# The residual parked in DRAM while the experts run, and the second expert's gate and up weights loaded into its place

**Trace summary.** The page is one execution under the profiler, slowest core; times in us unless marked ns, Lnnn a source line. Parts: engine busy times, 40 slices in busy tenths (PEclk is TensorE's granted clock), DMA queues, the critical chain, the costliest instruction groups (busy, mean ns, idle before and its releaser), DMA issues.

```text
span 1249.6 us, 18051 instructions
## 1 busy us (share of the span) xinstructions
PE 1209.1 (97%) x6256; PEld 1009.4 (81%) x6256; DVE 922.5 (74%) x950; ACT 709.0 (57%) x876; POOL 408.0 (33%) x399
## 2 busy tenths in 40 slices
PE   7999998999999999899999999999999999999998
PEld 6887987788778888578888888888888888886886
DVE  4222876677793325689999999999999999987452
ACT  4322315565562113467777777787778777765221
POOL 2110017655150000234355435543454445432000
PEclk9999999999999999899999999999999999999999
DMA  6995211111263211399999999999999999985521
GB/s 232 297 272 156 67 40 63 68 37 39 96 215 114 84 59 64 110 350 387 391 381 371 385 369 364 387 372 384 387 392 390 405 395 402 379 335 203 169 99 53
DMA packets 81409, 305.01 MB, mean 244 GB/s; under 512 B 32306, under 2 KB 35074, under 8 KB 53584
## 3 DMA queue, kind: packets, MB, share of 16 engines
q1 hardware_dynamic: 71136, 286.50, 62.4%
q0 software_dynamic: 10224, 17.85, 3.8%
HBM read 281.70 MB, written 42.13 MB: 259 GB/s over the span
## 4 chain that ended last, share of the span: by engine, by line
PE 57%; DVE 1%; ACT 1%; issue 0%; DVEq 0%; ACTq 0%
PE ps L490 17%; PE ps L492 17%; PE ps L491 17%; PE ps L2009 4%; PE ps L2016 1%; PE ps L2383 1%; PE ps L2308 1%; ACT whl L1392 0%; ACT mem L1345 0%; DVE whl L458 0%; DVE mem L1954 0%; DVE mem L1953 0%; ACT mem L1347 0%; DVE ahl L455 0%; PE ps L2032 0%
## 5 line engine op out<-in xcount | busy, mean ns | idle before, releaser
L455 DVE TENSOR_TENSOR whl<-mem,whl 128x2048 fp32r<-128x2048 f32 x203 | 464.0, 2288 | 27.5 <-ACT whl L1282 20.2
L490 PE MATMUL ps<-whl,ahl 128*128 128x512 f32 x1136 | 448.1, 394 | 1.3 <-ACT mem L1141 0.8
L492 PE MATMUL ps<-whl,ahl 128*128 128x512 f32 x1136 | 436.6, 384 | 0.0
L491 PE MATMUL ps<-whl,ahl 128*128 128x512 f32 x1136 | 435.8, 384 | 0.0
L1282 ACT ACTIVATE whl<-mem 128x2048 fp32r<-128x2048 f32 x198 | 379.9, 1919 | 95.8 <-PE ps L492 95.4
L490 PEld LDWEIGHTS ps<-whl,ahl 128*128 128x128 f32 x1136 | 214.6, 189 | 43.5 <-issue 3.5
L492 PEld LDWEIGHTS ps<-whl,ahl 128*128 128x128 f32 x1136 | 213.5, 188 | 43.0
L491 PEld LDWEIGHTS ps<-whl,ahl 128*128 128x128 f32 x1136 | 214.3, 189 | 38.9
L977 POOL DMA_INDIRECT y_rows<-mem x35 | 94.6, 2704 | 290.3 <-DVE mem L1888 284.7
L1064 ACT ACTIVATE mem<-mem 128x1024 bf16<-128x1024 f32 (+1 forms) x45 | 39.7, 882 | 149.1 <-DVE mem L1793 97.4
L972 POOL DMA_INDIRECT mem<-h_rows,mem x36 | 101.1, 2809 | 43.6 <-POOL mem L1021 30.0
(11 more groups left out here) (245 smaller groups left out, 1312.8 us busy)
## 6 DMA issues: line engine op xcount, KB each, us to landing
mem<-in_w_e_gate SPq DMA_DIRECT2D x66, 1024.0 KB, 7.4
mem<-in_w_e_up SPq DMA_DIRECT2D x66, 1024.0 KB, 7.2
mem<-in_w_e_down SPq DMA_DIRECT2D x66, 1024.0 KB, 8.0
x_parts<-ahl SPq DMA_DIRECT2D x9, 1024.0 KB, 7.9
ahl<-x_parts SPq DMA_DIRECT2D x9, 1024.0 KB, 4.8
mem<-in_x_prompt SPq DMA_DIRECT2D x16, 512.0 KB, 4.2
mem<-y_rows SPq DMA_DIRECT2D x14, 512.0 KB, 5.8
mem<-in_w_in SPq DMA_DIRECT2D x4, 1024.0 KB, 11.1
```

The costliest lines, as they stand in the source:

```text
L455: return which.tensor_tensor(out, full, hi.bitcast(F32), ALU.subtract)
L490: nc.tensor.matmul(out, act_hi, whl[:, 0, w_at], start=first, stop=False)
L491: nc.tensor.matmul(out, act_hi, whl[:, 1, w_at], start=False, stop=False)
L492: return nc.tensor.matmul(out, act_lo, whl[:, 0, w_at], start=False, stop=last)
```

**Starting point.**

| | before |
|---|---|
| median of 3 runs | 1250.52 us (1248.83 to 1251.94) |
| profiled execution | 1251.41 us, span 1249.6 us, mean granted clock 0.996 |
| busy share of the span | PE 97%, VectorE 74%, ScalarE 57%, GpSimd 33% |
| 440 to 460 us, out-projection | PE busy 20.00 of 20 us, DMA share 0.15 |
| 540 to 560 us, first expert blocks | PE busy 17.79 of 20 us, DMA share 0.93 |
| 800 to 900 us, expert blocks | PE busy 100.00 of 100 us, VectorE 96.39, DMA share 0.99 |
| 1115 to 1120 us, after the last gate and up | PE busy 4.36 of 5 us, DMA share 0.74 |
| 1120 to 1125 us | PE busy 5.00 of 5 us, DMA share 0.23, 89 GB/s |
| 1125 to 1130 us | PE busy 5.00 of 5 us, DMA share 0.03, 6 GB/s |

**Computes.**

```python
# 1024 prompt rows and 64 sample rows, width 1024, fp32
mixed = concat([rms_norm(o_attn), rms_norm(c)]) @ w_out      # the out-projection
x = x + mixed                                                # the residual
h = rms_norm(x, g_ffn)
idx, wts = hier_route(h, ...)                                # 2 of 32 experts for each row
x = x + moe_ffn(h, idx, wts, w_e_gate, w_e_up, w_e_down)     # (silu(h w_g) * (h w_u)) w_d
gate = sigmoid(rms_norm(x, g_ple) @ w_ple_gate)              # the last stage
return x + gate * (p @ w_ple_proj)
```

**Modification.** While the residual of each tile is made in the out-projection, it is also stored to a new DRAM tensor `residual_rows` (eight tiles of 512 KB). When two tiles are stored, their place in `R` takes one chunk of expert 1's gate and up weights (`ahead[0]` to `ahead[3]`), four loads of 1 MB. The four loads that fetched these chunks into `raw` now fetch those of expert 2, behind the same waits. At the end of the loads of the expert loop, right behind `w_ple_proj`, the eight tiles are read back into `R`, and VectorE waits for all of them ahead of the first addition to `R`. ScalarE and VectorE have the first two expert blocks written out ahead of their loops, since these read `ahead`; TensorE and GpSimd are as before.

```diff
+        ahead = [mem[:, CONST + CH * c:CONST + CH * (c + 1)] for c in range(4)]   # in the place of R
...
+            def keep_residual(t):
+                sp.dma_start(X1[t], R[:, t, :]).then_inc(s_xo[0], 16)
+
+            def load_ahead(c):
+                sp.wait_ge(s_xo[0], 16 * (5 + 2 * c + 2))
+                sp.wait_ge(s_mraw[c], 16)
+                sp.dma_start(ahead[c].rearrange("p (k n) -> p k n", k=4), expert_chunk(1, c)).then_inc(s_mraw[c], 16)
+
+            def load_third(c):
+                sp.wait_ge(s_mraw[c], 32)
+                load_expert_chunk(2, c, job(0, c) + 1)
...
                 sp.dma_start(H[t * P:(t + 1) * P], hb[t % 2]).then_inc(s_hst[t % 2], 16)
+                if t >= 2 and t % 2 == 0:
+                    load_ahead(t // 2 - 1)
+                keep_residual(t)
             for t in (NT - 2, NT - 1):
+                if t == TS:
+                    load_ahead(3)
...
                 if t == Q0:
-                    load_expert_chunk(1, 0, job(0, 0) + 1)
+                    load_third(0)
...
                     for c in (1, 2):
-                        load_expert_chunk(1, c, job(0, c) + 1)
+                        load_third(c)
...
-            load_expert_chunk(1, 3, job(0, 3) + 1)
-            with sp.Fori(1, NE - 1) as e:
+            load_third(3)
+            for c in (4, 5):
+                load_expert_chunk(1, c, 6 + c + 1)
+            with sp.Fori(2, NE - 1) as e:
...
             sp.dma_start(w_ple_late..., a["w_ple_proj"][0]...).then_inc(s_gp, 16)
+
+            for t in range(TS):
+                sp.dma_start(R[:, t, :], X1[t]).then_inc(s_xo[1], 16)
...
-            with act.Fori(0, NE, 2) as e0:
+            def two_blocks(e0, next_first=raw):
...
+            two_blocks(0, next_first=ahead)
+            with act.Fori(2, NE, 2) as e0:
+                two_blocks(e0)
...                                                     # the same on VectorE
             dve.wait_ge(s_mlv, J_PLE + 4)
+            dve.wait_ge(s_xo[1], 16 * (4 + TS))
             add_first_experts()
```

More of the change, by code:

```diff
@@ L251, in build_step @@
         TD = nc.dram_tensor("taps_by_channel", (C, TAPS), F32).ap()
+        X1 = nc.dram_tensor("residual_rows", (TS, P, D), F32).ap()
         H = nc.dram_tensor("h_rows", (TOKENS, D), F32).ap()
@@ L756, in _ @@
                 sp.dma_start(H[t * P:(t + 1) * P], hb[t % 2]).then_inc(s_hst[t % 2], 16)
+                if t >= 2 and t % 2 == 0:
+                    load_ahead(t // 2 - 1)
+                keep_residual(t)
             for t in (NT - 2, NT - 1):
+                if t == TS:
+                    load_ahead(3)
                 sp.wait_ge(s_h, t + 1)
                 sp.dma_start(H[t * P:t * P + rows_of(t)], hb[t % 2][0:rows_of(t)]).then_inc(s_hst[t % 2], 16)
+                if t < TS:
+                    keep_residual(t)
             for t in range(Q0, NT):
@@ L1276, in projected, with expert_hi @@
                     nc.scalar.activation(q_out[:, h * C:(h + 1) * C], bank(b), ACT.Copy).then_inc(s_convs, 1)
-            def expert_hi(J, slot, c, arrived, used, jobs=1):
+            def expert_hi(J, slot, c, arrived, used, jobs=1, source=raw):
                 act.wait_ge(s_mraw[c], arrived)
@@ L1281, in expert_hi @@
                     act.wait_ge(s_use, used)
-                nc.scalar.activation(whl[:, 0, slot * CH:(slot + 1) * CH], raw[c], ACT.Copy).then_inc(s_mhi, jobs)
+                nc.scalar.activation(whl[:, 0, slot * CH:(slot + 1) * CH], source[c], ACT.Copy).then_inc(s_mhi, jobs)
             for t in range(NT + 2):
@@ L1361, in _ @@
                     for i in range(4):
-                        expert_hi(None, slot(i), i, 16 * e + 32, 6 * e + (3 + i))
+                        expert_hi(None, slot(i), i, 16 * e + 32, 6 * e + (3 + i), source=next_first if b == 0 else raw)
                     out_left(1 - b, 6 * e + 6, 16 * e + 16, 2 * e + 2)
@@ L1778, in select, with expert_lo @@
                     chain(red(ek[k][:, at], rows(prod, NE), AX.X, ALU.add))
-            def expert_lo(J, slot, c, jobs=1):
+            def expert_lo(J, slot, c, jobs=1, source=raw):
                 dve.wait_ge(s_mhi, J + 1)
                 at = slice(slot * CH, (slot + 1) * CH)
-                lo_part(nc.vector, whl[:, 1, at], whl[:, 0, at], raw[c]).then_inc(s_mlv, jobs)
+                lo_part(nc.vector, whl[:, 1, at], whl[:, 0, at], source[c]).then_inc(s_mlv, jobs)
             SPLIT = 6
@@ L1906, in _, with two_blocks @@
             dve.sem_inc(s_hl, 1)
-            with dve.Fori(0, NE, 2) as e0:
+            def two_blocks(e0, next_first=raw):
                 for b in range(2):
@@ L1910, in _ @@
                     slot = lambda i: slot_of(6 * b + 6 + i)
-                    expert_lo(6 * e + 6, slot(0), 0)
+                    expert_lo(6 * e + 6, slot(0), 0, source=next_first if b == 0 else raw)
                     hidden(6 * e + 4, e + 1)
                     for i in (1, 2, 3):
-                        expert_lo(6 * e + (6 + i), slot(i), i)
+                        expert_lo(6 * e + (6 + i), slot(i), i, source=next_first if b == 0 else raw)
                     out_right(1 - b, 6 * e + 6, 16 * e + 16, 2 * e + 2)
@@ L1920, in _ @@
                     slots_lo(b, e + 3)
+            two_blocks(0, next_first=ahead)
+            with dve.Fori(2, NE, 2) as e0:
+                two_blocks(e0)
             J = job(NE, 4)
```

**After the run.** The edit hardly moved the run time (+0.44%).

The change made the kernel slower: 1254.8 us, median of 8 runs (1253.19 to 1258.31), against 1250.78 us (1248.1 to 1252.86) for the kernel before, run beside it. The ratio is 1.0044, 95% interval 1.0031 to 1.0056.

A forecast was written before the change was run, and what follows sets the result against it. The prediction took TensorE to bound the expert loop: 0 us from the front, stores free, and the late scatter's delay arriving whole, 1250.5 + 3 us; it forecast 1253.2 us, 8 times in 10 between 1249.8 and 1256.5 us.

The forecast's parts named there:

- this delay: Near the end: the residual's loads make the scatter of 1118.9 us land 2 to 3 us late, delaying ScalarE's rewrite of y.
- nothing is gained in front: Expert loop: weights already arrive in time, so loading those of expert 1 earlier removes no wait; 0 us expected.
- the early stall stays: First expert blocks: TensorE's 2.21 us stall sits behind a split waiting for a free slot of whl, not a load.
- the stores cost nothing: Out-projection: 8.4 MB of extra stores and loads spread over it cost nothing, as its DMA share is 0.15.
- VectorE's new wait for the residual itself costs nothing: Near the end: the residual's 4.2 MB fill the DMA engines until about 1130 us; VectorE first adds to R at 1135.
- the size of the late scatter: Near the end: the scatter beside the residual's loads takes 7.5 to 9 us, landing at 1126.4 to 1127.9 us.
- The other outcome that it named: Scatter's descriptors pass between the residual's and land within 5.5 us; time stays 1250.5 us; no chance of its own given.
- arrives whole: Last stage: the scatter's delay passes through w_ple_gate's splits and first additions to the end undiminished, 1250.5 + 3 us.

**Why the prediction was right in direction, and what its sum lacked.**

**The main cause.** The residual was brought back from DRAM by eight loads, 4.2 MB, that fly at the same time as the scatter of the last expert's output. Beside them that scatter lands in 8.1 us, without them in 3.3 to 3.5, and ScalarE may write the next block's output into the same tile only after that. Of the 4.8 us that it lands later 2.39 reach ScalarE, since before the change it landed some 2.4 us ahead of the product of TensorE that ScalarE waits for as well; at the end of the span they have grown to 4.14 us. Without the eight loads the kernel took 1250.44 us, as before (ratio 1.0001); with only the stores and the eight late loads put into the old kernel it took 1254.85 us, as the change (1254.8); with the same loads moved to the early expert blocks it took 1250.29 us. The change and the kernel with the moved loads transfer the same bytes; only the place differs.

**What the forecast was.** The prediction named this delay, and put 1253.2 us, 2.7 above the kernel before, with 8 chances in 10 for 1249.8 to 1256.5 us. That range also holds a time without any loss, and a change within 0.3% had the larger chance, 0.52 against 0.42 for slower. The measured loss is 4.0 us. So it is the traces that bear the mechanism out, not that the time lies in the range.

**Right: nothing is gained in front.** The prediction said that the expert loop is bound by TensorE although the DMA engines are up to 99% busy, so that weights which come earlier remove no wait. With the eight late loads left out, where only a gain could show, the ratio was 1.0001 (0.9992 to 1.0010), so a gain of up to 1 us is all that could hide. From 550 to 560 us the DMA share was 0.21 in that kernel and 0.99 before, and TensorE was busy for 10.00 of 10 us in both.

**Right: the early stall stays.** The prediction said that this wait of TensorE hangs on a free slot for split weights and not on a load. It was 2.21 us before and 2.27 us after, released by the same product of VectorE. Ahead of that product VectorE waited for ScalarE's part of a split (1.85 us before, 1.91 after), and ScalarE for TensorE to free the slot (1.26 and 1.32 us), in neither profile for a load.

**Right: the stores cost nothing, and VectorE's new wait for the residual itself costs nothing.** With the stores kept and the eight loads left out the kernel took 1250.44 us. In the profile after, the DMA strip of 1100 to 1140 us (one digit for each us) falls idle at about 1128 us, when the eight loads are through, and VectorE's first addition to the residual follows at 1135.14 us with no idle time ahead of it:

```profile
DMA  9999999999999999999999999975000885999999
```

```profile
1132.63 2.48 DVE L460 SCALAR_TENSOR_TENSOR whl<-mem,whl 128x1024 fp32r<-128x1024 f32 x2 [0.25 <-ACT whl L1423]
1135.14 0.69 DVE L1988 TENSOR_TENSOR mem<-mem 128x512 f32<-128x512 f32 x1
...
1136.77 0.69 DVE L1988 TENSOR_TENSOR mem<-mem 128x512 f32<-128x512 f32 x1 [0.21 <-DMA mem<-y_rows]
```

**Right: the size of the late scatter.** The prediction took 7.5 to 9 us for its landing, far above the lone scatters at the end (2.4 to 3.3 us) and near those under full load in the loop (9.2 to 11.6 us, less 1.8 for a longer issue), and 2 to 3 us of delay. It landed in 8.1 us, and ScalarE began 2.39 us later. The other outcome that it named, that the scatter slips through in 5.5 us, did not come. The scatter was issued at 1116.53 us, behind all eight loads, and landed before these were through; so it was neither put behind them nor let past them undelayed; it had its share of the engines. The Trainium skill, page "DMA: Bandwidth & Descriptors", section "Queues, rings and completion order", says that each DMA engine takes turns between the queues that have work, a packet at a time. The trace agrees so far: the scatter and the loads stand on two queues, and the scatter landed ahead of earlier loads but in 8.1 us in place of 3.3; the order of single packets no run here shows.

**Short: the delay does not arrive as it set out, it grows.** The prediction said that the delay goes through the splits of the last stage's weights to the first additions and "arrives whole", and forecast 1253.2 us. It did come whole as far as the first half of tile 0, which was turned 2.39 us late. The time was 1254.8 us, and in the traces 2.39 us of delay became 4.14 us at the end. The term that was left out is TensorE's clock: while the additions are late, TensorE has nothing to do for 3.23 us instead of 0.84, the granted clock then falls to its lower level of 1.2 GHz (0.50 from 1138 to 1141 us, where it was 1.00 before), and tile 1 is turned 1.42 us later than the delay alone explains. With more products that only fill time put into that gap the clock stayed at 1.00, and the stretch from tile 0 to tile 1, 8.49 us in the change, took 7.07 us as before. The other 0.31 us are a wait for scattered rows, whose read-back starts 3.1 us later, counted from the last block's transposes, since the last scatter starts 2.4 us later and lands in 3.1 us instead of 2.4; with only the stores and the eight late loads in the old kernel this step did not appear.

**What to carry to other kernels.**

Look for the wait that ends last, not for the busy share: DMA engines that are 99% busy in front of a TensorE that never waits have nothing to give, and earlier loads there only move the traffic. A hole in the DMA strip is not free space if a short transfer on the path flies through it; before a bulk load is put there, find which small transfer's landing somebody waits for, and put the load where no such wait hangs on it, even if the engines are fuller there. And when a delay makes an idle gap of TensorE longer, ask what a fall of the granted clock behind it would add; here it was 1.42 us on top of 2.7.

**What the runs showed that was not expected.**

A delay of 2.7 us at the start of the last stage cost 4.1 us, since the clock fell behind an idle gap of 3.23 us, while it did not behind one of 0.84 us in the kernel before. The length of the gap does not tell it all: behind the early stall of 2.21 to 2.27 us the granted clock fell in the profile of the change and of the kernel with more of the products that fill time (0.83 over 540 to 550 us), and stayed at 1.00 in the other four. And 4.2 MB of extra loads amid the first expert blocks, with the DMA engines at 343 to 386 GB/s, cost nothing that can be measured (ratio 0.9997, 0.9988 to 1.0006).
